# A decoder block on eight cores: earlier closing of head pairs, conv stores before a wait, GLU tails in own banks, GpSimd band quarters, and a second norm one tile ahead

### Which function is being tuned?

```python
h = rms_norm(x, g_pre_mix)
q, k, v, glu_in, z_ga, z_gc = split(h @ w_in)
# attention: 24 heads of 64 in 3 groups; group g looks at 128 keys, stride 1, 4 or 16
o_g = softmax(q k^T / 8 + bias(distance), causal band of 128 steps) v
o   = sum over g of softmax_g(lse_g) * o_g             # 8 heads, merged by their denominators
y_attn = o @ w_attn_out
# conv module
u, gate = split(glu_in + b_glu); u = u * sigmoid(gate)
u = causal depthwise conv, width 31 (u) + b_dw
y_conv = silu(layer_norm(u)) @ w_conv_out + b_conv_out
merged = sigmoid(z_ga) * y_attn + sigmoid(z_gc) * y_conv
x = x + rms_norm(merged @ w_mix_out, g_post_mix)
h = rms_norm(x, g_pre_ffn)
x = x + rms_norm((silu(h @ w_gate) * (h @ w_up)) @ w_ffn_out, g_post_ffn)
```

### Which lines change?

1. `NORM_AT`: each closing reciprocal and product is placed one group earlier. The special case that held back the `acc` copies of a pair's first group by one group is gone.
2. SyncE issues the eight stores of a conv block behind the write of u and ahead of the wait for that write; before, they came behind the eight read-backs.
3. The short GLU pieces of blocks 0 and 1 get PSUM banks 4 and 5 and gate tiles of their own, and leave the rotation of the slots.
4. The fourth band quarter of blocks 1 to 7 is built by GpSimd at the start of each group instead of by VectorE.
5. In the FFN, square, power and scale of tile 8 + i + 1 come ahead of the work on tile i.

```diff
@@ -193,7 +193,7 @@
     for k_ in range(8):
-        G_ = GROUP_OF[ITEM0[3 * hp_ + 2] + k_ // 2 * 2 + 1] + 2
+        G_ = GROUP_OF[ITEM0[3 * hp_ + 2] + k_ // 2 * 2 + 1] + 1
         NORM_AT.setdefault(G_, []).append((hp_, k_))
@@ -351,7 +351,9 @@
         self.slots += [(c, tt) for c in range(2, KC) for tt in (0, 1, 2, 3, -1)]
+        self.slots = [ct for ct in self.slots if ct not in ((0, -1), (1, -1))]
         self.slot_of = {ct: n for n, ct in enumerate(self.slots)}
+        self.sgh = [A.alloc("sgh%d" % i, [128, HALO], F32) for i in range(2)]
         nstep = 4 * (KC - 2)
@@ -386,6 +388,18 @@
+    def glu_out(self, c, tt, which):
...
+        if (c, tt) in self.slot_of:
+            return self.bank[self.slot_of[(c, tt)] % 2 * 2 + which][:, 0:HALO if tt < 0 else 512]
+        return self.bank[4 + c][:, which * HALO:(which + 1) * HALO]
...
+    def glu_gate(self, c, tt):
...
+        if (c, tt) in self.slot_of:
+            return self.sg[self.slot_of[(c, tt)] % 2][:, 0:HALO if tt < 0 else 512]
+        return self.sgh[c][:, :]
@@ -403,16 +417,26 @@
             if c >= 2:
+                e.wait_ge(*tk.at("wcv", c - 2, 2))
                 e.wait_ge(*tk.at("wcv", c - 2, 3))
...
-        def spread(c):
+        def store(m):
+            e.wait_ge(*tk.at("cv", m // 4, m % 4))
+            for k in range(2):
+                e.dma_start(out=self.s_d[CG * (2 * m + k):CG * (2 * m + k + 1)].rearrange("c f t -> f c t"),
+                            in_=self.cst[m % 6][:, k * TP:(k + 1) * TP]
+                            ).then_inc(*tk.dma("sd", m % 6, m) if k else tk.dma("sd", m % 6, m, "first"))
...
+        def spread(c, between=()):
...
             e.dma_start(out=self.u_d[c % 2], in_=self.uT[c % 2][:, :, :]).then_inc(*tk.dma("ud", c % 2, c))
+            for m in between:
+                store(m)
             e.wait_ge(*tk.at("ud", c))
@@ -434,18 +458,9 @@
         spread(1)
-        def store(m):
-            e.wait_ge(*tk.at("cv", m // 4, m % 4))
-            for k in range(2):
-                e.dma_start(out=self.s_d[CG * (2 * m + k):CG * (2 * m + k + 1)].rearrange("c f t -> f c t"),
-                            in_=self.cst[m % 6][:, k * TP:(k + 1) * TP]
-                            ).then_inc(*tk.dma("sd", m % 6, m) if k else tk.dma("sd", m % 6, m, "first"))
...
             taps(c)
-            spread(c)
-            for q in range(4):
-                store(4 * (c - 2) + q)
+            spread(c, range(4 * (c - 2), 4 * (c - 1)))
             if c == 5:
@@ -510,6 +525,8 @@
                 e.dma_start(out=self.wq[u][:, :, :], in_=self.w_qkv[weight_row(u)]).then_inc(*tk.dma("wq", u, u))
+            if c - 1 < KC:
+                self.pA_weights(e, c - 1, 3)
             for q in range(4):
@@ -545,18 +562,17 @@
         def glu(c, tt):
-            n = self.slot_of[(c, tt)]
             w = HALO if tt < 0 else 512
...
                 e.wait_ge(*tk.at("wg", c))
-            if n >= 2:
-                e.wait_ge(*tk.at("u", *self.slots[n - 2]))
+            if (c, tt) in self.slot_of and self.slot_of[(c, tt)] >= 2:
+                e.wait_ge(*tk.at("u", *self.slots[self.slot_of[(c, tt)] - 2]))
             k = 16 if tt < 0 else 4 * tt + 3
...
             for which in range(2):
-                ins = self.mm(e, self.bank[n % 2 * 2 + which][:, 0:w],
+                ins = self.mm(e, self.glu_out(c, tt, which),
                               [(self.wg[c % 3][:, which, kc * 128:(kc + 1) * 128],
@@ -588,6 +604,8 @@
                 e.wait_ge(*tk.at("u8", c))
+                if c == 0:
+                    e.wait_ge(*tk.at("u", 1, -1))
             if m >= 2:
@@ -646,14 +664,12 @@
         def gate(c, tt):
-            n = self.slot_of[(c, tt)]
-            w = HALO if tt < 0 else 512
             e.wait_ge(*tk.at("glu", c, tt))
-            if n == 0:
+            if (c, tt) == (0, 0):
                 e.wait_ge(*tk.at("vec"))
-            if n >= 2:
-                e.wait_ge(*tk.at("u", *self.slots[n - 2]))
-            e.activation(out=self.sg[n % 2][:, 0:w], in_=self.bank[n % 2 * 2 + 1][:, 0:w], func=AF.Sigmoid,
+            if (c, tt) in self.slot_of and self.slot_of[(c, tt)] >= 2:
+                e.wait_ge(*tk.at("u", *self.slots[self.slot_of[(c, tt)] - 2]))
+            e.activation(out=self.glu_gate(c, tt), in_=self.glu_out(c, tt, 1), func=AF.Sigmoid,
                          bias=self.vcol(c, 2)).then_inc(*tk.inc("sg", c, tt))
@@ -723,15 +739,15 @@
         tk = self.tk
-        if c >= 2 and q == 0:
+        if c >= 2 and q in (0, 3):
             e.wait_ge(*tk.at("conv", c - 2, 3))
-        if q == 0:
+        if q in (0, 3):
             e.wait_ge(*tk.at("wtap", c))
...
                         in1=self.mask[:, :].unsqueeze(1).broadcast_to([128, w, CG]),
-                        op=ALU.mult).then_inc(*tk.number("wcv", (c, q), "wcvp" if c == 0 else "wcv", 1))
+                        op=ALU.mult).then_inc(*tk.number("wcv", (c, q), "wcvp" if c == 0 or q == 3 else "wcv", 1))
@@ -756,18 +772,17 @@
         def glu(c, tt):
-            n = self.slot_of[(c, tt)]
             w = HALO if tt < 0 else 512
-            phases = lambda a: a[:, 0:w].rearrange("p (i f) -> p f i", f=NPH)
+            phases = lambda a: a.rearrange("p (i f) -> p f i", f=NPH)
             i0 = 0 if tt < 0 else HU + 512 // NPH * tt
...
                 e.wait_ge(*tk.at("ud", c - 2))
-            ins = e.scalar_tensor_tensor(out=dst, in0=phases(self.bank[n % 2 * 2]), scalar=self.vcol(c, 1),
-                                         in1=phases(self.sg[n % 2]), op0=ALU.add, op1=ALU.mult)
+            ins = e.scalar_tensor_tensor(out=dst, in0=phases(self.glu_out(c, tt, 0)), scalar=self.vcol(c, 1),
+                                         in1=phases(self.glu_gate(c, tt)), op0=ALU.add, op1=ALU.mult)
             if tt < 0:
-                if n == self.slot_of[(0, -1)]:
+                if c == 0:
                     e.wait_ge(*tk.at("cm"))
@@ -810,11 +825,11 @@
                     evac(n)
-                if tt >= 0:
+                if 0 <= tt < 3:
                     self.pA_weights(e, c - 1, tt)
...
                 squares(c - 2, q)
-        for q in range(4):
+        for q in range(3):
             self.pA_weights(e, KC - 1, q)
@@ -1213,9 +1228,8 @@
                 self.p2_evac_scalar(e, u, k)
-        for G in (NG, NG + 1):
-            for hp, k in NORM_AT.get(G, ()):
-                self.norm_reciprocal(e, hp, k)
+        for hp, k in NORM_AT.get(NG, ()):
+            self.norm_reciprocal(e, hp, k)
@@ -1294,10 +1308,6 @@
-        def opens_pair(G):
-            u, idx = ITEMS[GROUPS[G][0]]
-            return u > 0 and u % 3 == 0 and idx == 0
@@ -1307,24 +1317,21 @@
                 self.norm_product(e, hp, k)
-            if G > 1 and opens_pair(G - 2):
-                for gi in GROUPS[G - 2]:
-                    evac_pv(gi)
             if G == 1:
...
                                        in1=self.rstd_s[:, :], op0=ALU.mult, op1=ALU.mult).then_inc(*tk.inc("nm"))
-            if G > 0 and not opens_pair(G - 1):
+            if G > 0:
                 for gi in GROUPS[G - 1]:
...
                 self.p2_evac_vector(e, u, k)
-        for G in range(NG, NG + 3):
-            for hp, k in NORM_AT.get(G - 1, ()):
-                self.norm_product(e, hp, k)
-            if G == NG:
-                for gi in GROUPS[NG - 1]:
-                    evac_pv(gi)
+        for hp, k in NORM_AT.get(NG - 1, ()):
+            self.norm_product(e, hp, k)
+        for gi in GROUPS[NG - 1]:
+            evac_pv(gi)
+        for hp, k in NORM_AT.get(NG, ()):
+            self.norm_product(e, hp, k)
@@ -1637,8 +1644,10 @@
             if k == NJ + 2:
+                self.n2_pow(e, 8)
                 for i in range(8):
-                    self.n2_pow(e, 8 + i)
+                    if i < 7:
+                        self.n2_pow(e, 9 + i)
                     post_pow(i)
@@ -1727,10 +1736,13 @@
                              func=AF.Silu).then_inc(*tk.inc("sgf", n))
+            if half == 0:
+                self.n2_square(e, 8)
             for i in range(8):
...
                 if half == 0:
-                    self.n2_square(e, t + 8)
+                    if i < 7:
+                        self.n2_square(e, t + 9)
                     self.n2_evac(e, t + 8, 6)
@@ -1760,10 +1772,12 @@
                                     in1=self.bank[self.p6_pair(n) + 1][:, :], op=ALU.mult).then_inc(*tk.inc("a", n))
+            if half == 0:
+                self.n2_scale(e, 8)
             for i in range(8):
                 t = half * 8 + i
-                if half == 0:
-                    self.n2_scale(e, t + 8)
+                if t < 7:
+                    self.n2_scale(e, t + 9)
                 if t == 0:
...
                 else:
```

### What does the profiler show before the change?

How to read it: one execution, slowest core, us unless ns; L and a number is a source line. 1 busy time by engine, 2 the same in 40 slices (tenths; PEclk the granted TensorE clock), 3 DMA queues, 4 the chain that set the end, 5 groups by cost and what they waited for, 6 DMA issues and landing times.

```text
span 1375.3 us, 24890 instructions; the slowest of 8 cores (1361.9 to 1375.3 us)
## 1 busy us (share of the span) xinstructions
PE 1313.2 (95%) x9112; PEld 718.5 (52%) x9112; DVE 668.8 (49%) x772; ACT 536.8 (39%) x867; POOL 374.0 (27%) x427
## 2 busy tenths in 40 slices
PE   3898899999989989999999999999999999999997
PEld 2455456766766766766444444544444444444443
DVE  4778793366566566567744345942221342211223
ACT  4644433366667567566621122721111332111111
POOL 3656770065146236222000001711100120000000
PEclk9999999999999999999999999999999999999999
DMA  9576732233124223165362113538744113444011
GB/s 234 176 175 172 167 98 81 55 92 93 41 55 120 51 42 107 47 121 169 86 138 32 16 16 104 173 61 153 139 77 77 46 47 77 77 77 77 16 62 61
DMA packets 65558, 127.38 MB, mean 93 GB/s; under 512 B 5648, under 2 KB 40480, under 8 KB 65312
## 3 DMA queue, kind: packets, MB, share of 16 engines
q0 software_dynamic: 21344, 51.91, 23.0%
q1 hardware_dynamic: 42656, 68.65, 15.1%
q10 hardware_dynamic: 1440, 5.24, 1.3%
HBM read 155.06 MB, written 22.63 MB: 129 GB/s over the span
## 4 chain that ended last, share of the span: by engine, by line
PE 83%; DMA 5%; DVE 5%; issue 3%; SPq 1%; ACT 1%; POOL 0%; DVEq 0%; ACTq 0%; POOLq 0%
PE ps L320 64%; PE ps L1711 8%; PE ps L1399 4%; PE ps L1124 3%; PE ps L1099 2%; DMA xin<-x_own 2%; DMA u_d<-uT 2%; DMA s_d<-cst 1%; SPq L420 1%; DVE xsp L747 1%; PE ps L1700 1%; PE ps L1595 1%; DVE wcv L731 1%; DVE uT L767 1%; DVE tmp L1293 0%
## 5 line engine op out<-in xcount | busy, mean ns | idle before, releaser
L320 PE MATMUL ps<-h2T,wf 128*128 128x512 bf16 x1408 | 304.2, 379 | 0.0
L320 PEld LDWEIGHTS ps<-h2T,wf 128*128 128x128 bf16 x1408 | 137.8, 98 | 166.1
L320 PE MATMUL ps<-hT_own,wq 128*128 128x512 bf16 x768 | 175.5, 379 | 2.0 <-DVE qT L1252 2.0
L1761 DVE TENSOR_TENSOR aT<-sgf,ps 128x512 bf16<-128x512 f32 x88 | 60.5, 688 | 237.1 <-PE ps L320 237.1
L1728 ACT ACTIVATE sgf<-ps 128x512 f32<-128x512 f32 x88 | 52.6, 597 | 245.0 <-PE ps L320 245.0
L1711 PE MATMUL ps<-wf,aT 128*128 128x512 bf16 x660 | 144.1, 379 | 0.0
L1293 DVE SCALAR_TENSOR_TENSOR tmp<-ps,bias 128x1024 f32<-128x1024 f32 x96 | 113.0, 1219 | 52.3 <-PE ps L1099 51.4
L320 PE MATMUL ps<-hT_own,wglu 128*128 128x512 bf16 (+1 forms) x640 | 127.2, 354 | 10.5 <-DVE uT L767 9.8
L320 PE MATMUL ps<-hT_own,hT_halo 128*128 128x512 bf16 x512 | 116.3, 379 | 0.0
L320 PEld LDWEIGHTS ps<-hT_own,wq 128*128 128x128 bf16 x768 | 71.7, 98 | 83.7 <-issue 5.3
L320 PE MATMUL ps<-wq,hT_own 128*128 128x128 bf16 x1536 | 105.4, 221 | 0.0
(11 more groups left out here) (149 smaller groups left out, 1757.2 us busy)
## 6 DMA issues: line engine op xcount, KB each, us to landing
wf<-w_f POOLq DMA_DIRECT2D x55, 512.0 KB, 5.3
wq<-w_qkv POOLq DMA_DIRECT2D x12, 768.0 KB, 8.0
xin<-x_own SPq DMA_DIRECT2D x16, 512.0 KB, 11.8
x<-x_own SPq DMA_DIRECT2D x16, 512.0 KB, 16.8
y<-x SPq DMA_DIRECT2D x15, 512.0 KB, 2.6
bias<-bias SPq DMA_DIRECT2D x12, 512.0 KB, 6.2
xin<-x_halo ACTq DMA_DIRECT2D x10, 512.0 KB, 4.7
u_d<-uT SPq DMA_DIRECT2D x8, 520.0 KB, 5.5
```

Of the source, the lines that this page charges most:

```text
L320: ins = e.matmul(out, l, r, start=(start and i == 0), stop=(stop and i == len(pairs) - 1))
L1761: e.tensor_tensor(out=self.aT[:, j, qq * 512:(qq + 1) * 512], in0=self.sgf[n % 2][:, :], in1=self.bank[self.p6_pair(n) + 1][:, :], op=ALU. ...
```

### What were the times without the change?

| | us |
|---|---|
| time, median of 3 (range) | 1378.42 (1378.0 to 1379.52) |
| the profiled execution's own time | 1376.9 |
| its span, slowest core (all cores) | 1375.3 (1361.9 to 1375.3) |
| PE busy | 1313.2 |
| DVE busy | 668.8 |
| ACT busy | 536.8 |
| POOL busy | 374.0 |

### What was predicted before the run?

TensorE was taken as the bound, busy 1313 of 1375 us. Gains of 10.6 + 5 + 12 + 1.7 + 1, about 30 us, less 8 us, gave 22 us less: 1356 us, range 1346 to 1368.

### Faster or slower?

New time over old: 0.9898, so faster.

| | us |
|---|---|
| time after (executions of 1363.0 and 1364.8) | 1363.9 |
| ratio to the kernel before | 0.9898, 95% interval 0.988 to 0.9916 |
| the profiled execution's own time | 1363.0 |
| its span, slowest core (all cores) | 1361.5 (1348.7 to 1361.5) |

The account below looks back on a forecast made before the run.

Parts of the forecast that it names:

- earlier closing of the head pairs: Attention: TensorE's waits for acc copies, 10.6 us, nearly all go, and 5 us of slow clock over three closings.
- ScalarE's reciprocals: Attention closings: they now wait for fresh acc copies ahead of projection evacuations, in sixteen groups; a risk against the gain.
- The second norm: FFN: the 1.7 us of TensorE's waits there goes.
- The end of attention: End of attention: a group shorter, 1 us gained.
- the conv stage: Stage A: earlier stores, short pieces out of rotation and fewer VectorE bands remove most uT waits; some 12 us with the clock.
- the build moved to GpSimd: Conv stage: GpSimd, busy 24.58 of 28 us, gets 2.36 us more per block, so powers and sums may come late.
- took off 8 us: Whole kernel: an estimated deduction for GpSimd's added build and ScalarE's reciprocals waiting for fresh acc copies.
- The short pieces' own banks: Conv stage: out of the slot rotation, with a quarter fewer VectorE bands, they remove most of 9.8 us uT waits.
- The strongest way to the other side: GpSimd behind, six blocks stall TensorE 3 us plus 2 us slow clock; reciprocals cost 16 us: 1394 us; slower 0.05.

### Why the time came out where it did, and where the prediction missed

**The main cause of the 14 us is the earlier closing of the head pairs.** With that part alone, on the kernel before, the time was 1362.8 us, ratio 0.9881 (0.9867 to 0.9895), against 1363.9 us, ratio 0.9898 (0.988 to 0.9916), for the whole change. Attention, from the first to the last score matmul on the mean of the cores, fell from 397.9 us to 383.2 with this part alone and to 382.9 in the change. The prediction had said: 10.6 us of TensorE's waits for the acc copies go, and 5 us of slow clock behind them. That is 15.6 us, measured were 14.9; the waits of 10.6 us fell to none and the clock at the first closing rose from 0.58 to 1.00. It had also feared that ScalarE's reciprocals, now waiting for fresh copies, would delay projections; ScalarE does wait for them (8.3 us in six places on the slowest core), but TensorE's waits for a projection buffer held by ScalarE only went from 1.1 to 1.7 us.

**The second norm gave 2.8 us, where 1.7 had been said.** The FFN-out stretch took 297.7 us against 300.6, and 300.6 again with the closing alone changed. Between the times of these two kernels, 1363.9 and 1362.8 us, the gain does not show: stage A scatters by as much. The miss is the size: the sum took the wait and not what follows it. Before, two successive groups of eight transposes started 10.35 us apart, now 9.94 us. In the chain of work that ended last (start us, us, what), before and after:

```profile
1093.85 0.25 issue
1094.10 0.61 PE ps L1595 x8
...
1104.21 0.25 issue
1104.45 0.61 PE ps L1595 x8
```

```profile
1062.14 0.45 PE ps L1602 x8
1062.59 9.50 PE ps L1720 x44
1072.08 0.45 PE ps L1602 x8
```

Behind each stand of 0.25 us the eight transposes also took 0.16 us longer, at a granted clock of 1.00 in both kernels: 0.41 us a tile, over seven tiles 2.9 us. Why they take longer is not shown.

**The end of attention was to give 1 us and cost 0.8 us**: from the last score matmul to the first gate product it took 9.7 us against 8.9. TensorE waited there for gate weights, 2.2 us on the slowest core and 0.7 us on the mean, where before it did not. With the closing alone changed the stretch took 9.8 us and the wait was 0.6 us, so it comes with the closing; that the weights are late because they are wanted earlier is read from the trace, no run tested it.

**The step that failed is the conv stage: 12 us predicted, none came.** The mark of this stage is the start of the first score matmul, mean of the eight cores: 253.3 us before and 255.8 us after. The chain itself had been read rightly: ScalarE stood for the stores of `cst` (`s_d`), 10.2 us on the mean of the cores, VectorE's GLU product `uT` came late, and TensorE with it. On the slowest core before (us in total, times, longest):

```profile
ACT cst L666 <- DMA s_d<-cst: 15.5, 3, 6.5
```

Stores ahead of the wait took that to 0. With the quarter kept on VectorE, TensorE's waits for uT fell to 2.9 us. Three kernels had the quarter on VectorE and the stores late: the one before, that with the closing alone changed, and the changed one with quarter and stores both put back; there these waits were 7.2, 7.1 and 6.9 us. The mark came at 250.3 us with early stores, and at 253.3, 256.0 and 256.5 us in those three, so the early stores were worth 3 to 6 us. The time says 3.5 us, 1357.8 against 1361.3 us for the last of the three, at ratios 0.9848 (0.9834 to 0.9862) and 0.9875 (0.9849 to 0.9902) whose intervals overlap. At least half of the 12 us, then, was over-read, and the rest was eaten by the build moved to GpSimd, which put the mark back to 255.8 us.

**Why the build on GpSimd cost 5 us.** The mark was 255.8 us with the build on GpSimd and 250.3 us with that part alone taken back; the time was 1363.9 us against 1357.8, with intervals apart. The prediction priced the build by its length, 2.36 us, against GpSimd's busy share, and took off 8 us in all for that and the reciprocals. That the amount was of the right order was luck: the mechanism was another, and busy share could not show it. The build was put at the head of GpSimd's round, its work for one channel block, and there it needs two things that come late: taps that SyncE loads only behind the read-backs of block 1, and a `wcv` buffer that the conv of block 0 must have read. GpSimd stood 13.4 us for them in one round (mean of the cores; 19.6 on the slowest), with the norm's powers and the sums behind it in its program, and VectorE then waited 8.6 us for the powers. With these taps loaded earlier GpSimd still stood 12.5 us, now for the conv. The mark was then 255.7 us and the time 1360.8 us, ratio 0.9862 (0.984 to 0.9885), which is told apart neither from the change nor from the kernel with the quarter on VectorE. The same seven builds at the end of the round, behind powers and sums, cost nothing: mark at 249.1 us, VectorE's wait for powers 0, 1354.5 us, ratio 0.9822 (0.9784 to 0.9859). With the quarter on VectorE it was 0.9848 (0.9834 to 0.9862); the two intervals overlap, so whether GpSimd or VectorE should build it stays open.

**The short pieces' own banks moved a wait and gained nothing.** Before, TensorE stood 2.0 us at about 70 us for a slot, on every core. That stand is gone, but a few us later there are new ones, and TensorE then comes to the first conv, which can't start before u has been written to DRAM and read back. On the slowest core after the change:

```profile
75.69 3.61 PE L320 MATMUL ps<-hT_own,wglu 128*128 128x512 bf16 x16 [0.67 <-DVE uT L782]
80.00 3.61 PE L320 MATMUL ps<-hT_own,wglu 128*128 128x512 bf16 x16 [0.69 <-DVE uT L782]
```

Then it stood 9.2 us for u; on the other seven cores that wait was 0 to 5.8 us. Two kernels with late stores and the quarter on VectorE, which differ in stage A by these banks alone, reached attention at 256.5 us with them and 256.0 without; TensorE's waits for u were 5.2 and 3.8 us. The prediction did not ask what TensorE would meet next.

The range, 1346 to 1368 us, held the 1363.9 us; the gain was 14 us where 22 had been forecast. It held because the closing came out nearly as summed and because 8 us had been taken off for another reason, not because the conv stage was understood. The strongest way to the other side, GpSimd overloaded by 2.36 us a block, is refuted: moved to the end of the round, the same load cost nothing (1354.5 us).

### What carries over to other kernels?

Before work is moved to an engine with time to spare, ask what it will wait for at the place where it is put, and what stands behind it in that engine's program: the price was 2.4 us of work but 13 us of standing, and the cure was to put it last in the round, not to make it shorter. When a wait is taken away, follow the engine to its next wait: the stand for taps became a stand for a conv, the stand for a slot one for a DRAM round trip. A wait that comes once per tile can cost more than its own length: here 0.41 us for 0.25. And a gain of a few us in one stage is not read from one profiled execution of each kernel: the same stage A ended at 253.3 and at 256.0 us.

### What was not expected of the hardware?

VectorE and GpSimd slow each other. The scale of a tile (`xsp`) takes VectorE 1.28 us alone and 2.05 us beside GpSimd's sums, a band quarter 1.49 and 2.44 us; GpSimd's add takes 1.15 us when alone and 2.14 to 2.5 us beside them (slowest core of the changed kernel: at 109.7 us the add took 2.14 us, at 110.7 us the band quarter 2.44). VectorE's uT, one of whose inputs lies in PSUM, took 1.12 us beside such an add (113.1 us) and 1.13 us with GpSimd idle (before, 169.7 us). The Trainium skill, "GPSIMD Engine Reference", section "Specifications", says that GpSimd shares its SBUF interfaces with VectorE, with contention where a VectorE instruction has two SBUF inputs; by that rule, the trace agrees, and all of the slowed instructions have two. The same page, section "Engine selection", calls elementwise work with two inputs about twice as slow on GpSimd; here a band quarter took 2.36 us against 1.49, that is 1.6 times, and the measurement decides.

The round trip of u through DRAM, from the issue of the write of block 0 to TensorE's start on the conv, took 24.4 us on the slowest core after the change (69.3 to 93.7 us) and 17.4 to 21.0 us on the other seven; on the slowest core before it took 17.6 us.
